# Hybrid decoder layer on eight cores: idle products taken out, products of two chains paired, a head's gating moved off VectorE

### What does this kernel compute?

```python
def step(state, xs):                      # one chunk of one DeltaNet head
    q_i, k_i, u_i, w_i, attn_i, gc_i = xs
    v_new = u_i - einsum('bhcd,bhde->bhce', w_i, state)
    o_i = (einsum('bhcd,bhde->bhce', q_i * exp(gc_i)[..., None], state)
           + einsum('bhcj,bhje->bhce', attn_i, v_new))
    ...
    return state, o_i

def gated_rmsnorm(o, z, w):
    y = o * rsqrt(mean(o * o, axis=-1, keepdims=True) + EPS)
    return y * w * silu(z)
...
y = concatenate([y_lru, y_dn], axis=-1)   # 2048 wide
return x + einsum('bse,ed->bsd', y, w_out)
```

### What does the change do?

- `keep_busy` is gone, and with it the products without a reader in slots 7 and 8.
- In each quarter of a slot the two heads' `read`s stand directly behind each other, and so do their `solve`s and `carry`s; the gaps that lay between them come after the pair.
- The product of a head's output with its gate is made by GpSimd (`own_gate`), its scaling by ScalarE (`own_scale`); both were on VectorE.
- The low part of an output factor (`y_low`) is issued on VectorE one step of a slot sooner.

```diff
@@ gpsimd
+                def own_gate(h):
+                    pool.wait_ge(o_ready, h + 1)
+                    pool.wait_ge(z_gated, 2 + h // 4 + 1)
+                    nc.gpsimd.tensor_tensor(zcols(NH + h), o_sum, zcols(NH + h), ALU.mult).then_inc(o_scaled, 1)
...
                 for s in range(SLOTS):
                     for k in range(NC):
+                        if k == 0 and s > 1:
+                            own_gate(s - 2)
                         for n in o_split(s, k):
                             out_low(n)
...
+                own_gate(NH - 1)
@@ scalar
+                def own_scale(h):
+                    act.wait_ge(o_rec, h + 1)
+                    act.wait_ge(o_scaled, h + 1)
+                    nc.scalar.activation(zcols(NH + h), zcols(NH + h), ACT.Copy, scale=small[:, 6, h:h + 1]) \
+                        .then_inc(dn_y, 1)
...
+                    if k == 2 and s > 1:
+                        own_scale(s - 2)
...
+                own_scale(NH - 1)
@@ vector
                 def own_sum(h):
                     dve.wait_ge(attn_done, h + 1)
                     dve.wait_ge(o1_ready, h + 1)
+                    if h > 0:
+                        dve.wait_ge(o_scaled, h)
                     nc.vector.tensor_tensor(o_sum, attn_ps[lane(h)], o1, ALU.add).then_inc(o_ready, 1)
-                    dve.wait_ge(o_ready, h + 1)
-                    dve.wait_ge(z_gated, 2 + h // 4 + 1)
-                    nc.vector.tensor_tensor(zcols(NH + h), o_sum, zcols(NH + h), ALU.mult).then_inc(o_scaled, 1)
...
                     nc.vector.reciprocal(small[:, 6, h:h + 1], small[:, 5, h:h + 1]).then_inc(o_rec, 1)
-                    dve.wait_ge(o_rec, h + 1)
-                    dve.wait_ge(o_scaled, h + 1)
-                    nc.vector.tensor_scalar(zcols(NH + h), zcols(NH + h), small[:, 6, h:h + 1], None, ALU.mult) \
-                        .then_inc(dn_y, 1)
...
-                    for n in o_turned_chunk(s, k - 1):
+                    for n in o_turned_chunk(s, k):
                         y_low(n)
@@ tensor
-                def keep_busy(s, gap):
-
-                    if (s, gap) == IDLE_FROM:
-                        pe.wait_ge(vo_ready, 2 * NH)
-                    nc.tensor.matmul(aux[0][:, 0:2 * P], ident, consts[:, 0:2 * P], start=True, stop=True)
-
                 def fill(s, gap):
-
-                    if (s, gap) >= IDLE_FROM and not o_turned(s, gap) and not o_multiplied(s, gap):
-                        keep_busy(s, gap)
...
                         if s > 0:
                             read(s - 1, HALF_NC + i)
-                        fill(s, 6 * i)
                         if s < NH and i > 0:
                             read(s, i)
+                        fill(s, 6 * i)
                         fill(s, 6 * i + 1)
                         if s > 0:
                             solve(s - 1, HALF_NC + i)
-                        fill(s, 6 * i + 2)
                         if s < NH:
                             solve(s, i)
+                        fill(s, 6 * i + 2)
                         fill(s, 6 * i + 3)
                         if s > 0:
                             carry(s - 1, HALF_NC + i)
-                        fill(s, 6 * i + 4)
                         if s < NH:
                             carry(s, i)
+                        fill(s, 6 * i + 4)
                         fill(s, 6 * i + 5)
```

More of the change, by code:

```diff
@@ L101 @@
 V_SPLIT = 6
-IDLE_FROM = (7, 0)
 def o_head(n):
```

### What does the profiler show before the change?

The page is one execution under the profiler, slowest core; times in us unless marked ns, Lnnn a source line. Parts: engine busy times, 40 slices in busy tenths (PEclk is TensorE's granted clock), DMA queues, the critical chain, the costliest instruction groups (busy, mean ns, idle before and its releaser), DMA issues.

```text
span 609.5 us, 8795 instructions; the slowest of 8 cores (596.9 to 609.5 us)
## 1 busy us (share of the span) xinstructions
PE 549.2 (90%) x3326; PEld 426.4 (70%) x3326; DVE 408.1 (67%) x700; ACT 324.3 (53%) x522; POOL 260.9 (43%) x213
## 2 busy tenths in 40 slices
PE   3669999999999989979999988999999999997984
PEld 1235778888887867656777757877887878866773
DVE  1796568877798997768999867345455555535333
ACT  3633466674566445656777582624545445464332
POOL 0856342444244559996788817021010011034440
PEclk9779999999999999999999898999999999889999
DMA  8502336643665313221211011031112223024310
GB/s 206 193 0 70 104 109 180 172 127 111 171 177 142 96 45 89 75 103 43 59 44 53 1 41 44 8 119 45 42 45 51 51 95 87 1 69 139 105 34 34
DMA packets 38457, 51.49 MB, mean 84 GB/s; under 512 B 25552, under 2 KB 27024, under 8 KB 38416
## 3 DMA queue, kind: packets, MB, share of 16 engines
q1 hardware_dynamic: 38416, 50.94, 28.9%
HBM read 47.22 MB, written 3.70 MB: 84 GB/s over the span
## 4 chain that ended last, share of the span: by engine, by line
PE 53%; DVE 15%; POOL 13%; issue 7%; ACT 6%; DMA 4%; SPq 1%; ACTq 0%; DVEq 0%; POOLq 0%
PE pp L1544 12%; PE pp L1566 11%; POOL w_lo L624 7%; PE pair L1582 4%; PE pp L1692 3%; PE pair L1910 3%; DVE work L1089 3%; ACT w_hi L722 3%; PE pair L1892 2%; PE pair L1773 2%; PE pair L1646 2%; POOL dg_inv L455 2%; POOL zz L451 2%; PE pair L1917 2%; DMA w_raw<-in_w_q 2%
## 5 line engine op out<-in xcount | busy, mean ns | idle before, releaser
L624 POOL TENSOR_TENSOR w_lo<-w_raw,w_hi 128x1024 fp32r<-128x1024 f32 x28 | 69.0, 2465 | 173.6 <-ACT w_hi L722 173.6
L1544 PE MATMUL pp<-hT_hi,w_hi 128*128 128x512 f32 x256 | 106.3, 415 | 7.8 <-DVE hT_lo L1097 3.7
L1544 PE MATMUL pp<-hT_hi,w_lo 128*128 128x512 f32 x256 | 101.4, 396 | 0.0
L1544 PE MATMUL pp<-hT_lo,w_hi 128*128 128x512 f32 x256 | 101.1, 395 | 0.0
L1544 PEld LDWEIGHTS pp<-hT_hi,w_hi 128*128 128x128 f32 x256 | 48.6, 190 | 27.8 <-issue 7.6
L1310 DVE SCALAR_TENSOR_TENSOR work<-work,eglast,pair 128x128 f32<-128x128 f32 x48 | 16.6, 345 | 73.0 <-PE pair L1917 73.0
L1566 PE MATMUL pp<-hT_hi,w_hi 128*128 128x512 f32 x128 | 55.9, 437 | 3.3 <-DVE work L1153 2.1
L1544 PEld LDWEIGHTS pp<-hT_lo,w_hi 128*128 128x128 f32 x256 | 48.7, 190 | 10.8 <-issue 1.7
L1544 PEld LDWEIGHTS pp<-hT_hi,w_lo 128*128 128x128 f32 x256 | 48.8, 191 | 10.4
L1566 PE MATMUL pp<-hT_hi,w_lo 128*128 128x512 f32 x128 | 55.9, 437 | 0.0
L1566 PE MATMUL pp<-hT_lo,w_hi 128*128 128x512 f32 x128 | 53.5, 418 | 0.0
(11 more groups left out here) (255 smaller groups left out, 1336.6 us busy)
## 6 DMA issues: line engine op xcount, KB each, us to landing
grams<-in_xT SPq DMA_DIRECT2D x8, 512.0 KB, 11.4
w_raw<-in_w_k SPq DMA_DIRECT2D x8, 512.0 KB, 4.2
w_raw<-in_w_z SPq DMA_DIRECT2D x8, 512.0 KB, 5.0
work<-in_w_z SPq DMA_DIRECT2D x8, 512.0 KB, 3.6
work<-gc_rows SPq DMA_DIRECT2D x8, 512.0 KB, 6.4
w_raw<-in_w_x SPq DMA_DIRECT2D x8, 512.0 KB, 3.9
w_raw<-in_w_v SPq DMA_DIRECT2D x8, 512.0 KB, 3.7
w_raw<-in_w_o SPq DMA_DIRECT2D x8, 512.0 KB, 3.8
```

Source lines behind the costliest of these rows:

```text
L624: nc.gpsimd.tensor_tensor(w_lo[buf][:], w_raw[RAWS[unit][0]][:], w_hi[buf][:].bitcast(F32), ALU.subtract).then_inc(lo_split[buf], 1)
L1544: mm = nc.tensor.matmul(dst[:, cols], w[buf][:, d * P:(d + 1) * P], h[:, d, cols], start=(r == 0), stop=(r == PASSES * KT - 1))
```

### How long did it take before?

| | |
|---|---|
| time, median of 3 runs | 608.33 us (608.33 to 613.98) |
| the profiled execution's own time | 611.3 us |
| span of its slowest core (core 7) | 609.5 us; the cores 596.9 to 609.5 us |
| busy, share of the span | PE 90%, PEld 70%, DVE 67%, ACT 53%, POOL 43% |
| chain that ended last | PE 53%, DVE 15%, POOL 13%, issue 7%, ACT 6%, DMA 4% |
| slots 0 to 5 | 25.5 us each, up to about 526 us |
| slots 6, 7, 8 | about 526 to 552, 552 to 580, 580 to 597 us |
| after the last chunk | about 597 to 609.5 us |

### What was predicted before the run?

The prediction took TensorE's strictly ordered queue, with the chain of waits through it, to bound slots 7 and 8, and TensorE's own work slots 0 to 5. 608.3 - 5 - 5.2 - 1.5 = 597 us, within 589 to 605 us 8 times in 10.

### What happened to the run time?

New time over old: 0.9891, so faster.

The kernel took 603.44 us (median of 20 runs) against 610.09 us for the kernel before, measured beside it: a ratio of 0.9891, with a 95% interval of 0.9871 to 0.9911. It is 1.1% faster, by about 6.6 us.

The account below looks back on a forecast made before the run.

Parts of the forecast that it names:

- the idle products: Slots 7 and 8: they hold 9.9 us of TensorE's chain; removing them saves half, 5 us, since some only cover waits.
- VectorE's stalls: Slots 7 and 8: three issues of 1.86, 1.51 and 1.78 us behind gating and scaling vanish, 5.2 us together.
- the pairing: Over the nine slots: each head's product at a slot's end lies further ahead of its next read; guessed 1.5 us saved.
- the sooner low factor: Output products: it shortens their waits a little and may hold up VectorE as often; counted as nothing.
- Slots 0 to 5 stay bound by TensorE's own work: Slots 0 to 5: TensorE's own work stays the limit there; the change acts mostly in slots 7 and 8.
- the strongest way to a slower kernel: Slots 7 and 8: TensorE's clock falls to 1.2 GHz without idle products, about 612 us; slower by over 1%: chance 0.08.

### Why the total came near the forecast, and which of its steps failed

The forecast was 597 us from 608.3, 11.7 us less (for its terms: 5 us from the idle products, 5.2 us from VectorE's stalls, 1.5 us from the pairing), within 589 to 605 us. Measured were 603.44 us against 610.09: faster by over 1%, as forecast, but 6.6 us rather than 11.7. Two errors of opposite sign stand behind this, so that the total owes part of its fit to luck: the last two slots gained 14.7 us, more than all terms together, and slots that were taken to stay as they were lost up to 8.6 us.

**The main cause of the outcome.** The last two slots of the DeltaNet became 14.7 us shorter (23.9 and 21.3 us to 16.37 and 14.14), because idle products and VectorE's stalls went together (the sooner low factor is 1.3 us of it); and slots 2 to 6 became 8.6 us longer (four times 25.5 to 27.34 us, once 22.95 to 24.12) on four cores, 4.3 us on the four whose clock had fallen in slot 6 before. Of those 8.6 us, 5.9 go with one wait of ScalarE. The engine, which in the trace takes its instructions in the order of the program, reached the new scaling of a head's output before VectorE had made the reciprocal, idled 1.49 us, and held back the block inverse's copy, a table load of 1.28 us, a SiLU and the next solution, on which TensorE's chain hung. With this scaling one step later, and nothing else changed, slots 2 to 5 took 26.17 us and slot 6 22.94 us on the cores whose clock stayed up. That is shown by the slots alone: the whole kernel took 0.9829 (0.9749 to 0.9908) of the time before, which its interval doesn't separate from the full change's 0.9891 (0.9871 to 0.9911), and in slot 6 of five cores the clock fell. The other 2.7 us are the pairing of the two heads' products: alone in the kernel before it took each of slots 2 to 5 from 25.5 to 26.18 us. The two costs overlap. With the gating and scaling moved alone a slot took 27.38 us, and with both 27.34, so beside the wait the pairing costs nothing there, and putting back the old order alone wins nothing. The later scaling in the old order wasn't run.

**Right: the stalls of VectorE behind GpSimd.** The prediction read them off the chain as 5.2 us, three stretches of "issue". The same multiplication of 128 columns (the gating) took 0.29 us in slots where GpSimd ran nothing beside it, and up to 2.39 us when it was splitting an output weight. This is the row of before for that line (minimum, median and maximum in ns):

```profile
L1320 DVE TENSOR_TENSOR zs<-work,zs x6: 291/293/2391, 475.0 to 597.8; 128x128 f32<-128x128 f32 x6
```

Two of the three stretches lie behind the gating; the third, 1.78 us, lies behind the scaling, which took 1.89 us beside a split and 0.29 us elsewhere, and a fourth, also behind the scaling, wasn't counted (chain of before, core 7):

```profile
561.71 0.04 DVE zs L1333
561.74 0.93 issue
```

In the kernel before with gating and scaling moved and nothing else, the two slots fell by 2.75 and 2.35 us, 5.1 us together, and on core 3 "issue" in their chain fell from 18.2% of 45.2 us to 1.8% of 40.1 us. The Trainium skill, "SBUF — State Buffer", section "Who interferes with whom", says that a VectorE instruction with two inputs in SBUF contends with a GpSimd instruction that reads SBUF, and that the shared pair of ports is an exclusive lock for which the order of issue decides who is blocked. The trace agrees: 2.32 us of gating ended with a split of 2.35 us that had begun 0.17 us ahead of it.

**Wrong in size: the idle products.** The prediction took half of the 9.9 us that they held on the chain, adding it to the stalls as if the two were independent. They aren't. Idle products out alone gave 1.9 to 2.8 us and 2.2 us, about 4.5 together; the gating and scaling moved alone gave 5.1 us, since TensorE then had a full queue in which idle products held 13.5 us. Both together, with the sooner low factor but in the old order of products, gave 14.9 us, of which the low factor is 1.3 us: 4 us more than the two one by one. The step that failed is the sum. Two things kept the idle products' own share small when they went alone, and no run separates them: TensorE then stood before VectorE's stalls (waits of up to 2.3 us), and its clock fell for 10.2 us in slots 7 and 8 together. By the cores of that run, 3.4 us more at the lower clock lengthened a slot by 0.4 to 1.6 us, so an estimate for 10.2 us is 1 to 5 us, as much as the whole excess.

**Wrong: the pairing, forecast to save 1.5 us over the slots.** Alone it saved 3.0 and 1.5 us in slots 7 and 8, because the gating then ran just ahead of GpSimd's split and was no longer stalled, and it cost 0.67 us in each of slots 2 to 5, because the second head's read then waits (0.62 us idle) ahead of three products that used to cover its state. The kernel with it alone took 0.9992 (0.9972 to 1.0012) of the time before. Beside the other parts its gain in slots 7 and 8 is gone with the stalls. What it is worth beside them lies elsewhere. With everything but the pairing the kernel took 0.9984 (0.9940 to 1.0028) of the time before: slots 3 to 5 were as long as in the full change (27.38 us), slots 7 and 8 as short (16.15 and 14.14 us), but TensorE's clock fell for 3.4 us or more in slots 2 and 6 of every core, so that they took 28.2 us and 26.5 us or more, for 27.34 and 24.12 us paired with the clock up, and the end was 0.9 to 1.3 us longer on six cores. From slot 2 to the end that is 5.0 us on the mean of the cores (3.4 to 7.7 us), beside 5.7 us between the ratios 0.9984 and 0.9891. But the pairing does not by itself keep the clock up: with the pairing alone it fell in slot 6 of all eight cores, and with the scaling one step later in slot 6 of five. Why it falls where it does stays open.

**Wrong: "Slots 0 to 5 stay bound by TensorE's own work".** That was the largest miss, 7.4 us. It looked at what leaves VectorE and not at what the scaling meets on ScalarE. The scaling takes only 0.40 us there; its wait costs 1.17 us a slot beside the pairing, and 1.88 us a slot without it (27.38 us for 25.5).

**Wrong: the sooner low factor, forecast as nothing.** It was worth 0.1 us in slot 7, 1.16 us in slot 8 and 0.1 to 0.7 us behind it. With it undone the kernel took 0.9921 (0.9896 to 0.9947) of the time before; the totals alone don't separate this from the full change.

**The clock**, the strongest way to a slower kernel: it didn't fall in slots 7 and 8 of the full change. (The granted 0.61 in slot 6 of before, from which this was feared, is that of cores 4 to 7; on cores 0 to 3 it stayed at 1.00 there.) It did fall with the idle products out alone, for 3.4 to 6.8 us in slot 7 of every core and as much again in slot 8. It stayed up there with the idle products and the stalls both present, with the stalls gone and the idle products present, and with both gone. So the idle products did hold the clock as long as VectorE's stalls were there, and weren't needed once they had gone.

### What carries over to other kernels?

When work moves to an engine with spare time, look at what that engine has queued behind it: an operation of 0.40 us that waits for another engine's result costs the wait to everything behind it, and one step later in the order it cost nothing here. Judge filler work and stalls together, since removing either alone shows the other, and ask of each what it does to the clock. Where a kernel has a unit of work that repeats, its length from one fixed product to the next, per repetition and core, separates gains from losses of 0.1 us, where the whole kernel's time varies by several microseconds.

### What was not expected of the hardware?

- TensorE's clock fell to its lower level (0.52 over a window of 3.5 us on core 3, and on all eight cores) in slot 2 of both kernels that had the gating and scaling moved and the products in the old order, each time beside a wait of TensorE inside a full stretch. The line of that wait with the gating and scaling moved alone, timeline of TensorE, core 3:

```profile
431.32 1.34 PE L1746 MATMUL pp<-grams,zz 64*64 64x64 f32 x16 [1.54 <-ACT zz L915]
```

  In the full change the same place had waits of 0.62 and 0.61 us, and the clock stayed at 1.00. That the length of the wait decides isn't shown: slots 3 to 5 of the kernels in the old order had the same wait of 1.5 us and kept the clock up.
- How busy TensorE had been ahead of a fall doesn't tell whether it comes. With the idle products out alone the clock fell behind 2.50 us in which TensorE was busy 0.56 us. In slot 6 of the kernel before it fell on cores 4 to 7 behind a stretch in which TensorE was almost always busy, and on cores 0 to 3 it stayed up behind the same instructions. The windows are core 7, ahead of the fall and in it, then core 0 at the same place of its program:

```profile
524.00:528.50 4.50, 4.30 (x74) 3.57 (x73) 3.04 (x8) 1.82 (x6) 0.00 (x0) 1.00 0.00 0
528.60:538.80 10.20, 10.08 (x61) 7.21 (x58) 3.75 (x12) 6.49 (x12) 2.34 (x1) 0.50 0.11 30
...
527.00:531.50 4.50, 4.29 (x74) 3.57 (x73) 3.04 (x8) 1.82 (x6) 0.00 (x0) 1.00 0.00 0
531.50:541.80 10.30, 9.48 (x88) 6.63 (x85) 6.41 (x18) 8.67 (x17) 2.80 (x2) 1.00 0.08 10
```

  The 10.2 us at the lower clock made the slot 4.3 us longer.
- The multiplication of 128 columns of a head took 0.46 us on GpSimd by the profile's records, and 0.29 us on VectorE when undisturbed.
